# Splitting the softplus of six attention tiles into hi and lo halves for the triangle products

### What does this kernel compute?

```python
z = jnp.einsum("bhqd,bhkd->bhqk", qb, kb) * scale
mask = jnp.arange(end)[None, :] < jnp.arange(start, end)[:, None]
log_keep = jnp.where(mask, jax.nn.log_sigmoid(-z), 0.0)          # minus softplus(z)
between = lax.cumsum(log_keep, axis=3, reverse=True) - log_keep
a = jnp.where(mask, jnp.exp(jax.nn.log_sigmoid(z) + between), 0.0)
outs.append(jnp.einsum("bhqk,bhkd->bhqd", a, v[:, :, :end].astype(jnp.float32)))
```

### What does the change do?

Before, tiles 0 to 6 had their softplus split into `sp_hi` (rounded to fp32r) and `sp_lo` (the rest), each multiplied by the triangle as an fp32r product; tiles 7 to 13 were multiplied whole, as f32. After, only tile 7 is whole: tiles 8 to 13 are split too, by two more VectorE instructions each (a copy, a subtraction), and TensorE does their triangle product as two fp32r products and waits for the split instead of the softplus. The carry products of these tiles stay f32. ScalarE's reuse of a softplus buffer waits for the split where there is one. The buffers are those of the first tiles.

```diff
-    WHOLE_FROM = NT
+    WHOLE_TILES = range(NT, 8)
+
+    def split(t):
+        return t not in WHOLE_TILES
+
+    def splits_to(t):
+        return sum(split(i) for i in range(t + 1))
...
                 b = t - Z_RING
-                if b >= WHOLE_FROM:
+                if b >= 0 and split(b):
+                    act.wait_ge(sp_split, splits_to(b))
+                elif b >= 0:
                     act.wait_ge(s_ready, b + 1)
-                elif b >= 0:
-                    act.wait_ge(sp_split, b + 1)
...
-                if t >= WHOLE_FROM:
+                if not split(t):
                     return
                 if t >= 2:
                     dve.wait_ge(s_ready, t - 1)
                 s_parts = sp_hi[0:r, t % 2, 0:w], sp_lo[0:r, t % 2, 0:w]
                 dve.wait_ge(sp_made, t + 1)
                 nc.vector.tensor_copy(s_parts[0], v).then_inc(sp_hi_made, 1)
-                dve.wait_ge(sp_hi_made, t + 1)
+                dve.wait_ge(sp_hi_made, splits_to(t))
                 nc.vector.tensor_tensor(s_parts[1], v, s_parts[0].bitcast(F32), ALU.subtract).then_inc(sp_split, 1)
-                if t:
+                if 0 < t < NT:
...
-                if t >= WHOLE_FROM:
+                if not split(t):
                     pe.wait_ge(sp_made, t + 1)
                     tri, one, parts_of = neg_tri[:].bitcast(F32), neg_one[:].bitcast(F32), (sp[:, t % Z_RING, :],)
                 else:
-                    pe.wait_ge(sp_split, t + 1)
+                    pe.wait_ge(sp_split, splits_to(t))
                     tri, one, parts_of = neg_tri[:], neg_one[:], (sp_hi[:, t % 2, :], sp_lo[:, t % 2, :])
```

### What did one profiled run look like?

One profiled execution on the slowest core, in us unless ns is written; L12 is line 12 of the kernel. 1 busy time (PEld: TensorE's weight loads), 2 busy tenths in 40 slices (PEclk: granted clock), 3 DMA queues, 4 the chain that ended last, 5 costly groups with the idle time before them and its releaser, 6 DMA issues.

```text
span 272.5 us, 3941 instructions; the slowest of 8 cores (269.5 to 272.5 us)
## 1 busy us (share of the span) xinstructions
PE 262.3 (96%) x1484; PEld 220.5 (81%) x1484; DVE 177.2 (65%) x246; ACT 167.5 (61%) x240; POOL 24.9 (9%) x42
## 2 busy tenths in 40 slices
PE   8789999999999999999999999999999999999991
PEld 3568888778999999999879747778888888888881
DVE  3286811727853106458973565898999797978974
ACT  3367667845402037055556676669989697797852
POOL 5100000002010113131232310000000000000000
PEclk9999999999999999999999999999999999999998
DMA  5999989729912000000799998069999999999802
GB/s 163 227 311 325 338 268 298 263 78 331 321 43 77 2 0 0 2 0 0 213 307 333 313 349 343 1 180 289 259 307 350 340 337 346 318 307 339 327 7 77
DMA packets 17219, 59.20 MB, mean 217 GB/s; under 512 B 2336, under 2 KB 2848, under 8 KB 17200
## 3 DMA queue, kind: packets, MB, share of 16 engines
q1 hardware_dynamic: 17056, 58.74, 66.7%
q10 hardware_dynamic: 144, 0.20, 0.2%
HBM read 58.41 MB, written 0.52 MB: 216 GB/s over the span
## 4 chain that ended last, share of the span: by engine, by line
PE 85%; DVE 6%; DMA 4%; ACT 2%; issue 1%; DVEq 0%; ACTq 0%
PE psum L1166 19%; PE psum L1317 16%; PE psum L1064 14%; PE psum L1351 14%; PE psum L1260 3%; DMA x_raw<-xt 3%; PE psum L1151 3%; PE psum L1211 2%; PE psum L1112 2%; PE psum L1197 2%; PE psum L1243 2%; PE psum L1228 2%; DMA head<-head 1%; PE psum L1096 1%; PE psum L1328 1%
## 5 line engine op out<-in xcount | busy, mean ns | idle before, releaser
L770 DVE TENSOR_TENSOR rc_lo<-raw,rc_hi 128x1024 fp32r<-128x1024 f32 x49 | 57.3, 1220 | 7.2 <-ACT rc_hi L573 6.9
L1166 PE MATMUL psum<-xt_hl,rb_hi 128*128 128x320 f32 (+2 forms) x224 | 51.1, 316 | 0.2 <-DVE k_tail L852 0.2
L573 ACT ACTIVATE rc_hi<-raw 128x1024 fp32r<-128x1024 f32 x49 | 48.8, 1050 | 1.2 <-DMA raw<-w_all 1.1
L770 DVE TENSOR_TENSOR rb_lo<-raw,rb_hi 128x1024 fp32r<-128x1024 f32 x33 | 39.3, 1220 | 12.4 <-ACT rb_hi L573 12.1
L573 ACT ACTIVATE rb_hi<-raw 128x1024 fp32r<-128x1024 f32 x33 | 33.9, 1053 | 10.3 <-PE psum L1166 7.5
L1166 PEld LDWEIGHTS psum<-xt_hl,rb_hi 128*128 128x128 f32 x224 | 37.9, 188 | 0.5 <-issue 0.4
L1064 PE MATMUL psum<-wv_hi,xt_hl 128*128 128x512 f32 x112 | 35.0, 392 | 2.6 <-DVE xt_hl L787 2.6
L1166 PE MATMUL psum<-xt_hl,rb_lo 128*128 128x320 f32 (+2 forms) x112 | 35.3, 315 | 0.0
L1064 PEld LDWEIGHTS psum<-wv_hi,xt_hl 128*128 128x128 f32 x112 | 21.0, 188 | 7.5 <-issue 3.0
L1064 PE MATMUL psum<-wv_lo,xt_hl 128*128 128x512 f32 x56 | 21.8, 389 | 0.0
L677 ACT ACTIVATE a_buf<-psum 128x384 f32<-128x384 f32 (+5 forms) x14 | 7.1, 505 | 23.1 <-PE psum L1228 17.0
(11 more groups left out here) (208 smaller groups left out, 485.8 us busy)
## 6 DMA issues: line engine op xcount, KB each, us to landing
raw<-w_all SPq DMA_DIRECT2D x91, 512.0 KB, 14.1
row<-x_rows SPq DMA_DIRECT2D x9, 512.0 KB, 7.8
x_raw<-xt SPq DMA_DIRECT2D x7, 520.0 KB, 11.1
x_tok<-x_rows SPq DMA_DIRECT2D x1, 512.0 KB, 12.6
g_final_b<-g_final SPq DMA_DIRECT2D x1, 512.0 KB, 10.9
head<-head SPq DMA_DIRECT2D x1, 396.0 KB, 3.9
x_raw<-xt SPq DMA_DIRECT2D x1, 256.0 KB, 4.8
raw<-w_all SPq DMA_DIRECT2D x1, 256.0 KB, 5.1
```

Source lines behind the costliest of these rows:

```text
L573: nc.scalar.activation(parts(n)[0], raw[raw_slot(n)][:], ACT.Copy).then_inc(hi_done, 1)
L770: nc.vector.tensor_tensor(lo, raw[raw_slot(n)][:], hi.bitcast(F32), ALU.subtract).then_inc(lo_done, 1)
L1166: ins = nc.tensor.matmul(dst, w, x, start=(k == 0 and i == 0), stop=(k == KT - 1 and i == len(passes) - 1))
```

### What were the times without the change?

| what | value |
|---|---|
| time, median | 274.99 us (lowest 274.7) |
| time of the profiled execution | 274.18 us |
| span of its slowest core | 272.5 us (cores 269.5 to 272.5) |
| TensorE matmul busy | 262.3 us, 96% of the span |
| VectorE busy | 177.2 us, 65% |
| ScalarE busy | 167.5 us, 61% |
| TensorE's share of the chain that ended last | 85% |
| the triangle products (line 1211), share of that chain | 2% |

### What was predicted before the run?

TensorE was taken to bound slots 8 to 13 and the kernel behind tile 13. Tile 13's 1.1 us split cancels against VectorE's earlier work, leaving 0.4 us from its shorter product: 274.5 us, range 273.4 to 275.7.

### Faster or slower?

The kernel now needs 0.73% more time.

The changed kernel takes 276.26 us (median of 20 runs) against 274.19 us for the kernel before (20 runs beside it): a ratio of 1.0073, 95% interval 1.0051 to 1.0095, so about 2.0 us slower (1.4 to 2.6). The prediction was 274.5 us, slightly faster. Ratios, and the counts of cores further down, leave out the executions in a slower state, some per cent longer, in which cores of a die show a lower granted clock than the others.

A forecast was written before the change was run, and what follows sets the result against it.

The forecast's parts named there:

- an f32 triangle product of 512 columns gets 0.4 us shorter: Triangle products on TensorE: 1.02 us as f32, 0.62 us as two fp32r products; about 1.9 us less over six tiles.
- the splits of tiles 8 to 12 stay hidden: VectorE's copy and subtraction, 1.1 us together at 512 columns, stay hidden: softplus is ready over 1 us before TensorE reaches it.
- tile 13's own split is paid for by VectorE coming earlier: At tile 13 the split adds 1.1 us, but VectorE's work moves up by about as much, so its product begins as before.
- forecast: 1.7: Ahead of tile 13: TensorE comes at about 160.1 us, waits some 1.7 us and begins the product at about 161.8 us.
- forecast: 0.4: The shorter product of tile 13 itself leaves a gain of 0.4 us, which should last to the end.
- a pause may lower TensorE's clock: At tile 13, one of two ways to the other side: the pause lowers TensorE's granted clock; kernel about 275.7 us.
- the other side of the forecast: Hi halves don't move up or the clock falls: tile 13 begins 1.1 us late, about 275.7 us; chance of slower 0.01.

### Why was the prediction wrong?

The kernel took 276.26 us where 274.5 us was forecast, and 274.19 us before. The main cause: the splits of the last three tiles, 11 to 13 (a VectorE copy and a subtraction each), lie on TensorE's path, and each makes it stop, for 0.78, 1.11 and 1.24 us, where before it stopped for 0.18 us in all. Of these 2.95 us more, the shorter products give back only some 1.5 us. In cores at full clock the stage (from the triangle product of tile 7 to the first transpose behind the output projection) lasts 1.46 us longer, in two separable parts: splitting tiles 8 to 12 with tile 13 whole makes it 0.63 us longer than before (32.16 against 31.53 us), splitting tile 13 alone 0.83 us (32.36 us).

- **That an f32 triangle product of 512 columns gets 0.4 us shorter was right in size**, where TensorE does not stop ahead of it. Splitting tiles 8 to 10 alone, 960 columns, made the stage 0.74 us shorter (0.75 us by that price) and the kernel 1.0 us faster, 0.9965 of before (0.9937 to 0.9992).
- **That the splits of tiles 8 to 12 stay hidden was the step that failed.** It held for 8, 9 and 10. The prediction took each split at 1.1 us or less, from a row of the trace before in which the subtraction began ahead of GpSimd's addition and ran undisturbed. In tiles 11 and 12 of the changed kernel GpSimd's addition to the carry starts within 0.1 us of the split, since both wait for the same softplus, and the subtraction took 1.44 and 1.66 us instead of 0.63 and 0.69, ending about half a microsecond behind the addition each time; a convolution step ahead of them, held in the same way, took 0.98 instead of 0.29 us. With the additions left out, tiles 8 to 12 split and tile 13 whole, the subtractions were at 0.62 and 0.69 us, the stage 1.72 us shorter and the kernel 0.9961 of before (0.9930 to 0.9992); the same additions left out of the kernel before changed nothing (1.0006, 0.9977 to 1.0035). So the collisions alone turn a gain of 1.09 us into a loss of 0.63 us.
- **Such collisions stood in the trace before the change.** There, in the first seven tiles, which were split all along, a subtraction of 448 columns took 1.47 us where it began beside an addition, and one of 512 columns 0.69 us where it began ahead of one. A mean or a single row for an instruction hid that it has two prices. The Trainium skill, page "SBUF — State Buffer", section "Who interferes with whom", says that a VectorE instruction with two SBUF inputs contends with a GpSimd instruction that reads SBUF; the same page, section "Summary: rules for kernel authors", says that the second to issue is blocked until the first is done. The traces agree in the main: the subtraction that began beside an addition ended 0.48 and 0.55 us behind it, 0.14 to 0.15 us less than it takes alone. The softplus instruction, with one operand in PSUM, took 0.68 us beside an addition as without one.
- **That tile 13's own split is paid for by VectorE coming earlier failed with it.** The two lo halves of weight chunks that VectorE makes ahead of tile 13 did not move up: VectorE was still at tile 12's split. In the changed kernel with the additions left out this step held: tile 13 began 20.71 us after tile 7, 0.14 us off the kernel before, behind a pause of 1.81 us (forecast: 1.7), and cores at full clock ended the stage 0.25 us earlier than before (forecast: 0.4).
- **That a pause may lower TensorE's clock was named, but only for the other side of the forecast.** It is a cost of its own. In the changed kernel with the additions left out TensorE paused 1.81 us ahead of tile 13, and three of eight cores had a granted clock of 0.50 (the 1.2 GHz level) behind it and lost 1.6 to 3.1 us; with tile 13 alone split and a pause of 1.41 us, four cores lost about 1.5 us. Over all timed executions of these two kernels 35 of 72 and 34 of 80 records of a core had a mean granted clock of 0.992 or less, in those of the kernel before beside them 50 of 240 and 12 of 144. In the changed kernel's profile it was one core of eight. Since the time is the slowest core's, leaving out the additions with tile 13 split made the stage shorter on five cores and the kernel still 1.0044 of before (1.0015 to 1.0073).

What stays open: the stage's 1.46 us is inside the measured interval of 1.4 to 2.6 us, and no row shows what the remaining half a microsecond of the median is, if it is more than noise. Fallen clocks are not shown to be it: in the changed kernel's timed executions 23 of 152 records of a core had a mean granted clock of 0.992 or less, no larger a share than in one of the two sets of the kernel before.

### What carries over to other kernels?

Work handed to a second engine to spare the bound one is free only while that engine has slack in its program order right there: the same split gained 0.74 us of the stage in tiles 8 to 10 and cost 0.83 us in tile 13, so decide tile by tile. Price an instruction from rows in which the neighbours are as busy as they will be after the change; a VectorE subtraction of two SBUF tiles cost 0.69 us alone and 1.66 us beside a GpSimd addition that was released by the same event. In a kernel on many cores, a pause of the bound engine can cost more than its length: look at every core's granted clock behind it.

### What did the runs show of the hardware?

- A VectorE subtraction of SBUF operands that begins beside a GpSimd addition is held until the addition ends (1.44 and 1.66 us instead of 0.63 and 0.69). So was a copy from SBUF to SBUF: in the kernel before, one of 448 columns that began beside an addition took 1.46 us and ended 0.25 us behind it; another of that width took 0.39 us. The additions were longer too in the changed kernel, 1.34 and 1.54 us against 1.14 and 1.29 us for the same widths before; there VectorE's copy had begun 0.05 and 0.03 us ahead of them.
- TensorE's granted clock fell to the 1.2 GHz level on three and four cores of eight behind single pauses of 1.81 and 1.41 us, and not on the others in the same execution; behind a pause of 0.58 us it fell on none. The Trainium skill, page "TensorE: Matmul & The Clock Gate", section "Part 1: The HAM clock gate (the "warmup" mystery)", gives 1.2 and 2.4 GHz as the two levels; the traces agree (0.50 and 1.00).
